# Delta rule: first inversion level as one predicated write, its quarters inside the product, and another order of work around inversion and output

## What was changed

The constants get a mask of the pairs below the diagonal. GpSimd writes the identity into all of `inv_t` early in the stage. The matrix `lt` is formed with its sign turned (`neg_beta_k`), so ScalarE's copy of a step needs no factor. Level 0 of a quarter is then one predicated write of `lt` into `inv_t` and one transpose into `inv`, in place of a transpose, a multiplication by the mask, a subtraction from the identity and a transpose. Quarters 0 to 2 are listed behind the score pairs that stand between the chunks of the last block of the qkv product. The decays and the exponential of the reach are listed in the block before. Behind the product, the convolution is split into its first tap and its Silu, the last block's eviction is ScalarE's, and steps, convolutions and gate chunks are listed in another order. At the stage's end ScalarE calls a square root on a spare tile ahead of the squares of the second chunk, and the last two gate chunks are taken behind the gating of the first heads.

```diff
     after = (p[:, None] > p[None, :]).astype(np.float32)
-    gdn = np.concatenate([upto, after, np.ones((P, P), np.float32), pairs[:, :, 1].reshape(P, -1), pairs[:, 5:, 0].reshape(P, -1)],
+    gdn = np.concatenate([upto, after, np.ones((P, P), np.float32), pairs[:, 0, 0], pairs[:, 1:, 1].reshape(P, -1),
+                          pairs[:, 5:, 0].reshape(P, -1)],
                          axis=1)
...
                                rate=GDN_H, reach=2 * GDN_H, neg_in=GDN_H, norms=2 * TT * GDN_H, inv_norms=2 * TT * GDN_H,
-                               beta_k=TT * GDN_H, o_scale=TT * GDN_H, ba_t=SEQ).items():
+                               beta_k=TT * GDN_H, neg_beta_k=TT * GDN_H, o_scale=TT * GDN_H, ba_t=SEQ).items():
             gdn_t[name] = stage_const[:, first:first + cols]
...
         gdn_under = {(b + 2, 2): [("after_conv", 2 * b), ("after_conv", 2 * b + 1)] for b in range(qkv_blocks - 2)}
-        for p in range(4):
-            gdn_under.setdefault((qkv_blocks - 2, p), []).append(("decay", p))
-        gdn_under[qkv_blocks - 1, 0] = [("reach", 0)]
-        for n in range(6):
-            gdn_under.setdefault((qkv_blocks - 1, 1 + n // 2), []).append(("score", n))
+        gdn_under.setdefault((qkv_blocks - 2, 0), []).extend([("decay", 0), ("decay", 1)])
+        gdn_under.setdefault((qkv_blocks - 2, 1), []).extend([("decay", 2), ("decay", 3)])
+        gdn_under.setdefault((qkv_blocks - 2, 2), []).append(("reach", 0))
+        for q in range(3):
+            gdn_under.setdefault((qkv_blocks - 1, 1 + q), []).extend([("score", 2 * q), ("score", 2 * q + 1), ("invert", q)])
...
         last = 2 * qkv_blocks - 4
-        gdn_after = [("score", 6), ("score", 7), ("invert", 0), ("conv", last), ("gate", (0, 0)), ("conv", last + 1), ("evac", 0),
-                     ("gate", (0, 1)), ("after_conv", last), ("gate", (0, 2)), ("after_conv", last + 1), ("conv", last + 2),
-                     ("step", 0), ("step", 1), ("step", 2), ("conv", last + 3), ("gate", (0, 3)), ("step", 3), ("after_conv", last + 2),
-                     ("step", 4), ("step", 5), ("after_conv", last + 3), ("gate", (1, 0)), ("step", 6), ("step", 7), ("step", 8),
+        gdn_after = [("score", 6), ("score", 7), ("invert", 3), ("conv", last), ("conv", last + 1), ("evac", 0), ("gate", (0, 0)),
+                     ("silu", last), ("silu", last + 1), ("gate", (0, 1)), ("after_conv", last), ("step", 0), ("step", 1),
+                     ("conv", last + 2), ("gate", (0, 2)), ("after_conv", last + 1), ("step", 2), ("step", 3), ("silu", last + 2),
+                     ("conv", last + 3), ("gate", (0, 3)), ("after_conv", last + 2), ("step", 4), ("step", 5), ("silu", last + 3),
+                     ("gate", (1, 0)), ("after_conv", last + 3), ("step", 6), ("step", 7), ("step", 8),
                      ("gate", (1, 1)), ("step", 9), ("step", 10), ("step", 11), ("gate", (1, 2)), ("step", 12), ("step", 13),
...
+                pool.wait_ge(S["ident_loaded"], 16)
+                see["gdn_ones_set"].up(pool.tensor_copy(heads(gdn_t["inv_t"]), ident[:, :].rearrange("p (a i) -> p a i", a=1)
+                                                        .to_broadcast([P, TT * GDN_H, P])))
                 see["gdn_g_ready"].take(pool)
...
-                def invert(_):
-                    pe.wait_ge(S["gdn_s_taken"], 8)
+                def invert(q):
+                    if q == 3:
+                        pe.wait_ge(S["gdn_s_taken"], 8)
...
+                see["rstd_ready"].take(act)
                 see["gdn_z_ready"].take(act)
...
+                tapped = {}
+                def tap_last(u):
+                    see["tp_ready"].take(act)
+                    for c in range(2):
+                        last = act.activation(conv[:, u % 2 * BANK + c * SEQ:u % 2 * BANK + (c + 1) * SEQ],
+                                              bank(tp, (see["tp_ready"].n - 1) % 2, c * SEQ, SEQ), ACT.Copy, scale=tap(GDN_CONV - 1, 2 * u + c))
+                    see["turned_hi"].up(last)
+                    tapped[u] = see["tp_ready"].n
+                def silu(u):
+                    cols = slice(u % 2 * BANK, (u % 2 + 1) * BANK)
+                    act.wait_ge(S["tp_free"], 2 + tapped[u])
+                    see["gdn_conv_done"].up(act.activation(conv[:, cols], conv[:, cols], ACT.Silu))
+                def evac_last(_):
+                    wait_evacuated(act, qkv_g, blocks - 2)
+                    wait_block(act, qkv_g, blocks - 1)
+                    for tok in range(TT):
+                        last = act.activation(gdn_t["block"][:, tok * BANK:(tok + 1) * BANK], acc_of(qkv_g, blocks - 1, 0, tok), ACT.Copy,
+                                              scale=rstd[:, tok:tok + 1])
+                    last.then_inc(S["dve_evac"], 1)
                 def after_conv(u):
...
                             act.wait_ge(S["tp_ready"], y_read[t - 4])
-                        see["gdn_y_ready"].up(act.activation(gdn_t["y"][:, q * BANK:(q + 1) * BANK], bank(mx, t % 2), ACT.Copy, scale=-1.0))
+                        see["gdn_y_ready"].up(act.activation(gdn_t["y"][:, q * BANK:(q + 1) * BANK], bank(mx, t % 2), ACT.Copy))
                     if t >= 2:
...
                 gate_chunk((3, 1))
+                act.activation(warm[:, :], eps[:, :], ACT.Sqrt)
                 for hp in range(pairs):
...
                 gate_chunk((3, 2))
-                gate_chunk((3, 3))
                 for h in range(GDN_H):
+                    if h == 2:
+                        gate_chunk((3, 3))
                     if h >= 2:
...
                         step.up(dve.tensor_tensor(beta_k, beta_k, r_k, ALU.mult))
+                        step.wait(dve)
+                        step.up(dve.tensor_scalar(gdn_t["neg_beta_k"], beta_k, -1.0, None, ALU.mult))
                         see["gdn_q_scaled"].up(dve.tensor_scalar(inv_norms[:, 0:of_tokens], inv_norms[:, 0:of_tokens], GDN_DK ** -0.5, None,
...
                             last = dve.scalar_tensor_tensor(out=gdn_t["lt"][:, h * P:(h + 1) * P], in0=bank(mx, 0, c * P, P),
-                                                            scalar=beta_k[:, h:h + 1], in1=decays[:, c * P:(c + 1) * P],
+                                                            scalar=gdn_t["neg_beta_k"][:, h:h + 1], in1=decays[:, c * P:(c + 1) * P],
                                                             op0=ALU.mult, op1=ALU.mult)
...
-                def invert(_):
-                    for q in range(4):
-                        y, inv = part("y", q), part("inv", q)
-                        see["gdn_s_taken"].wait(dve)
-                        step.up(dve.transpose(y, part("lt", q)))
-                        step.wait(dve)
-                        step.up(dve.tensor_tensor(heads(y), heads(y), four_of(3 * P), ALU.mult))
-                        step.wait(dve)
-                        step.up(dve.tensor_tensor(heads(inv), ident[:, :].rearrange("p (a i) -> p a i", a=1).to_broadcast([P, 4, P]), heads(y),
-                                                  ALU.subtract))
-                        step.wait(dve)
-                        see["gdn_pairs_ready"].up(dve.transpose(part("inv_t", q), inv))
+                def invert(q):
+                    if q == 0:
+                        see["gdn_ones_set"].take(dve)
+                    see["gdn_s_taken"].wait(dve)
+                    step.up(dve.copy_predicated(heads(part("inv_t", q)), four_of(3 * P).bitcast(U32), heads(part("lt", q))))
+                    step.wait(dve)
+                    see["gdn_pairs_ready"].up(dve.transpose(part("inv", q), part("inv_t", q)))
...
                 steps = dict(after_conv=after_conv, decay=lambda n: None, reach=reached, score=score, invert=invert, conv=convolve,
-                             step=step_of, gate=gate_chunk, evac=lambda n: scaled_evac(qkv_g, blocks - 1, block_t, BANK))
+                             step=step_of, gate=gate_chunk, evac=lambda n: None, silu=lambda n: None)
                 for i in range(1, blocks):
...
                     see["gdn_o1_taken"].up(dve.tensor_tensor(o1[:, cols], gdn_bank(hp), o1[:, cols], ALU.add))
-                gate_chunk((3, 2))
-                gate_chunk((3, 3))
                 see["gdn_o_root"].take(dve)
...
                 gated(1)
+                gate_chunk((3, 2))
                 for h in range(GDN_H):
-                    if h + 2 < GDN_H:
+                    if h >= 2 and h + 2 < GDN_H:
                         gated(h + 2)
...
                     lo_part(inner_t, 2 * h, lambda k: ROWS["gdn_o"] + k % 2)
+                    if h == 1:
+                        gate_chunk((3, 3))
+                    if h < 2:
+                        gated(h + 2)
                 residual(out_g, 1.0)
...
```

(8 more changed lines are left out.)

## The computation

```python
def gdn_mixer(h, w_in, conv_w, a_log, dt_bias, norm_g, w_out):
    qkv, gate, b_raw, a_raw = jnp.split(h @ w_in, [...], axis=-1)
    qkv = silu(causal_depthwise_conv(qkv, conv_w))          # 4 taps
    q, k, v = split into 8 heads; q, k l2-normalised
    beta = sigmoid(b_raw)
    g = -exp(a_log) * softplus(a_raw + dt_bias)
    # per chunk, G = cumsum(g), decay[i, j] = exp(G_i - G_j):
    L = strict_lower((beta * k) @ k.T * decay)
    A = I + L
    sol = triangular_solve(A, [beta * v, beta * k * exp(G)])
    attn = lower(q @ k.T * decay)
    v_new = u - w @ state
    o = (q * exp(G)) @ state + attn @ v_new
    o = rmsnorm(o, norm_g) * silu(gate)
    return o @ w_out
```

## Baseline

| | before |
|---|---|
| median of three runs | 2008.83 us |
| time of the profiled execution | 2013.93 us |
| its span | 2012.2 us |
| TensorE busy (PE) | 1926.9 us, 96% |
| VectorE busy (DVE) | 1218.6 us, 61% |
| ScalarE busy (ACT) | 989.9 us, 49% |
| GpSimd busy (POOL) | 64.2 us, 3% |
| granted TensorE clock | 0.984 |

### One profiled run, no edit

The page is one execution under the profiler, slowest core; times in us unless marked ns, Lnnn a source line. Parts: engine busy times, 40 slices in busy tenths (PEclk is TensorE's granted clock), DMA queues, the critical chain, the costliest instruction groups (busy, mean ns, idle before and its releaser), DMA issues.

```text
span 2012.2 us, 26368 instructions
## 1 busy us (share of the span) xinstructions
PE 1926.9 (96%) x9384; PEld 1615.0 (80%) x9384; DVE 1218.6 (61%) x1668; ACT 989.9 (49%) x1482; POOL 64.2 (3%) x94
## 2 busy tenths in 40 slices
PE   9999989999999999899999999978989999989998
PEld 7888777888788887688888887868878788878886
DVE  5554785555555568655555567887556556655564
ACT  5444665544544455654444446633355543334444
POOL 1000000000000000000000001010000012100000
PEclk9999999999999999899999999989989999999999
DMA  7555434665585553256565555422135543336453
GB/s 225 188 183 186 124 115 144 188 187 188 184 258 188 187 181 130 76 180 189 186 206 161 177 179 173 140 80 64 52 102 167 163 151 116 105 114 209 150 186 115
DMA packets 215891, 316.88 MB, mean 157 GB/s; under 512 B 16658, under 2 KB 115208, under 8 KB 215536
## 3 DMA queue, kind: packets, MB, share of 16 engines
q1 hardware_dynamic: 212704, 306.76, 48.7%
q0 software_dynamic: 3024, 8.75, 1.3%
q10 hardware_dynamic: 64, 0.02, 0.0%
HBM read 314.41 MB, written 3.16 MB: 158 GB/s over the span
## 4 chain that ended last, share of the span: by engine, by line
PE 86%; DVE 8%; ACT 4%; issue 1%; DMA 0%; SPq 0%; DVEq 0%; ACTq 0%
PE acc L780 50%; PE acc L785 24%; PE tp L740 3%; DVE w_lo L2071 2%; PE tp L1215 1%; PE tp L906 1%; PE mx L1215 1%; DVE arena L2563 1%; ACT w_hi L1433 1%; DVE arena L2316 1%; PE mx L1354 1%; PE mx L1355 1%; DVE x L2143 1%; PE mx L1270 0%; PE mx L1096 0%
## 5 line engine op out<-in xcount | busy, mean ns | idle before, releaser
L2071 DVE TENSOR_TENSOR w_lo<-w_raw,w_hi 128x1024 fp32r<-128x1024 f32 (+1 forms) x589 | 712.7, 1218 | 519.5 <-ACT w_hi L1433 517.7
L1433 ACT ACTIVATE w_hi<-w_raw 128x1024 fp32r<-128x1024 f32 (+1 forms) x589 | 612.8, 1047 | 564.1 <-PE acc L785 544.7
L780 PE MATMUL acc<-w_hi,norm_hi 128*128 128x512 f32 x1488 | 475.9, 401 | 4.1 <-DVE norm_lo L2090 3.5
L780 PE MATMUL acc<-w_hi,norm_lo 128*128 128x512 f32 x1488 | 461.9, 392 | 0.0
L785 PE MATMUL acc<-w_lo,norm_hi 128*128 128x512 f32 x1488 | 397.0, 389 | 0.0
L780 PEld LDWEIGHTS acc<-w_hi,norm_lo 128*128 128x128 f32 x1488 | 281.7, 190 | 60.2
L785 PEld LDWEIGHTS acc<-w_lo,norm_hi 128*128 128x128 f32 x1488 | 279.2, 188 | 58.5
L780 PEld LDWEIGHTS acc<-w_hi,norm_hi 128*128 128x128 f32 x1488 | 274.1, 191 | 59.5 <-issue 3.1
L780 PE MATMUL acc<-w_hi,inner_hi 128*128 128x512 f32 (+1 forms) x864 | 267.7, 391 | 6.6 <-DVE inner_lo L2090 5.1
L780 PE MATMUL acc<-w_hi,inner_lo 128*128 128x512 f32 (+1 forms) x864 | 263.2, 386 | 0.0
L785 PE MATMUL acc<-w_lo,inner_hi 128*128 128x512 f32 (+1 forms) x864 | 227.3, 385 | 0.0
(11 more groups left out here) (308 smaller groups left out, 1345.6 us busy)
## 6 DMA issues: line engine op xcount, KB each, us to landing
w_raw<-in_ffn_w_gu SPq DMA_DIRECT2D x352, 256.0 KB, 3.0
w_raw<-in_ffn_w_down SPq DMA_DIRECT2D x88, 512.0 KB, 4.5
w_raw<-in_pool_w_in SPq DMA_DIRECT2D x64, 512.0 KB, 3.6
w_raw<-in_gdn_w_in SPq DMA_DIRECT2D x48, 512.0 KB, 4.0
w_raw<-in_pool_w_out SPq DMA_DIRECT2D x32, 512.0 KB, 4.2
w_raw<-in_mla_w_in SPq DMA_DIRECT2D x26, 512.0 KB, 3.6
w_raw<-in_gla_w_in SPq DMA_DIRECT2D x24, 512.0 KB, 3.6
w_raw<-in_diff_w_in SPq DMA_DIRECT2D x24, 512.0 KB, 4.4
```

What stands on the lines that cost most here:

```text
L780: pe.matmul(acc_of(g, i, part, tok, 0, w), t[:, tile * SEQ + tok * P:tile * SEQ + (tok + 1) * P], b_hi, start=t is hi and k + kk == 0, sto ...
L1433: act.activation(slot(w_hi, g, i, p, 0, n), slot(w_raw, g, i, p, 0, n), ACT.Copy).then_inc(S["rounded"], 1)
L2071: dve.tensor_tensor(slot(w_lo, g, i, p, 0, n), slot(w_raw, g, i, p, 0, n), slot(w_hi, g, i, p, 0, n).bitcast(F32), ALU.subtract).then_inc( ...
```

## Forecast, written ahead of the run

TensorE bounds the whole span, but VectorE holds it up where the change acts. About 26 us of waits and slow clock, less some 10 us given back, net 16 us: 1993 us, range 1984 to 2003.

## On the chip

Run time went down by 0.85%.

The kernel after took 1993.83 us, the median of four runs (1993.36 to 1994.11), against 2008.94 us before, the median of four (2008.31 to 2014.24). The ratio is 0.9915, with a 95% interval of 0.9903 to 0.9928.

What follows compares the result with a forecast made beforehand.

Steps and rivals of the forecast that it cites:

- the output: Before the output's first turn: 4.7 us of waiting, ended by the gating, now ahead of the weight splits; some 2 us clock.
- The wait ahead of the scores: Before the score matmuls: 3.2 us to win, ended by ScalarE's exponential, which now runs earlier, with 1.5 us of clock.
- The three quarters between the scores: Inversion's first level between score matmuls: 4.3 us of VectorE work roughly fills about 4.1 us free; each predicated write 0.73 us.
- the way to a slower kernel: Last qkv product: quarters delay weight splits, TensorE starves, its clock drops, time becomes 2017 us; chance of slower 0.03.
- 26 us of waits and slow clock: Sum of what can be won before the inversion steps, before the scores and before the output's first turn: about 26 us.
- gave back 10 of them: Convolutions and weight splits stay on VectorE, which then limits that stretch, so some 10 us of the gain are lost.
- the standing still before the inversion: Before the inversion steps: 12.5 us of TensorE standing still and about 2.5 us of slow clock can be won.
- the 4.7 us of the gating: Within TensorE's 16.6 us idle before the turning matmuls: waits ended by VectorE's own work, 4.7 and 2.1 us.

## Looking back

### Why the prediction was right, and where its steps missed

The forecast was 1993 us, 16 us less than before; measured were 1993.83 us and a ratio of 0.9915 (0.9903 to 0.9928), 15 us by the medians. The total and the direction held.

The main cause of the measured outcome is that TensorE no longer stands still between the last scores and the inversion's first step. That gap went from 25.4 us to 8.1 us, and with the 4.9 us that the scores became longer it is 12.4 us of a stage that is 20.4 us shorter in the traces. It was VectorE's queue that held TensorE there: with the eviction of the product's last block (two operations of 0.70 us) put back on VectorE the way to the last inversion matmul grew by 1.3 us, and with the four operations put back for each quarter of the first level, in the new order, the stage grew by 6.9 us.

The second cause is the output, forecast at 4.7 us of waiting and 2 us of slow clock, 6.7 us together. It gave 7.3 us (46.1 to 38.8 us from the last product with the state to the next stage's weights), and 5.7 us when this part alone was added to the kernel before. The mechanism had a second half, though. The forecast put the whole wait down to the gating standing behind the splits of weights. In the trace of before, ScalarE first loads the square root's table behind the last square:

```profile
1475.28 1.28 ACT L1969 ACT_TABLE_LOAD   x1
```

and only then come, on the chain of waits, VectorE's two splits:

```profile
1477.86 2.36 DVE w_lo L2071 x2
```

From the end of the squares to the first gating are 5.4 us before and 0.9 us after. Of these 4.5 us the load, which the kernel after has ahead of the squares, makes 1.3, and the way from the root to the gating 3.2. The two edits were not run apart.

The predicated write and the new order of work depend on each other. In the old order the write alone made the stage 3.0 us shorter, where its chain is 5.7 us shorter; in the new order taking it away costs 6.9 us. The new order without it gains 6.3 us up to the last inversion matmul, and both together 13.1 us (138.0 to 124.9 us from the last sum of squares). The forecast did not divide the gain so. Of the order, only the eviction was run by itself; which of its other parts carries the rest is not shown.

Three steps missed:

- The wait ahead of the scores, forecast to give 3.2 us and 1.5 us of clock, gave 0.9 us (29.4 to 28.5 us). The scores no longer wait for ScalarE's exponential, but the decays, which now come two at a time, wait 2.3 us for theirs. It is the same chain in another place: in both traces ScalarE's Silu waits 2.86 us for VectorE's convolution, and a table load of 1.28 us and the exponential follow. The slow clock has moved too: before, the first 16 score matmuls took 3.63 us, after, the last 16 took 3.50 us, where the other groups of 16 take 1.95 to 2.05.
- The three quarters between the scores were to fill VectorE's free time. They filled more than that: the scores took 20.6 us instead of 15.7, with 5.1 us of TensorE's waiting put down to VectorE. That is in part what the forecast named as the way to a slower kernel, the quarters holding TensorE up inside the product. The quarters were also longer than reckoned: the four writes took 4.1 us in place of 2.9, since the first took 1.86 us. With all four quarters behind the product the scores took 14.8 us, and the stage was as long (207.2 us against 206.8). Hiding them in the product is worth nothing here; making them shorter is.
- The forecast listed 26 us of waits and slow clock and gave back 10 of them, since VectorE would be the limit. VectorE is the limit there, but 10 was too much: 20.4 us came in the stage of the traced executions, and 20.5 us when the kernel was traced again. Term by term, the standing still before the inversion gave 17.3 us where 15 were forecast, the wait ahead of the scores 0.9 in place of 4.7, the output 7.3 in place of 6.7, and the longer scores took 4.9 back in place of 10; the steps took 0.2 more.

The forecast also named the 4.7 us of the gating among the waits between the product and the inversion. That wait stands at the output, at 1481.57 us of the trace of before; the sum takes it only there, so the sum is not hurt.

That the medians met 16 us so closely is partly luck: the stage's net was 4 us more than forecast, and the earlier stages hid about as much. The spans of the two traced executions differ by 19.9 us, and the medians by 15.1. The traced execution of before was a long one (2013.93 us, with a median of 2008.94), and both traced executions of after came to the stage's last sum of squares at 1289.5 and 1290.1 us, as late as that one (1290.0 us). Three variants with the same code up to there came at 1285.5, 1285.1 and 1283.7 us. So some 4 to 5 us of the stage's gain are missing from the medians, it seems because the kernel after ran its earlier stages in the longer way in both traces, and by their times in all eight runs. That most runs of before had the shorter way is argued from their times; they have no trace. Nor is it shown that the change has no part in it: the variant with the four operations ran in both ways by its times (1993.6 to 1995.9 us three times, 2000.7 and 2001.5 us), but the kernel after was never seen in the shorter one. Why one kernel keeps to one way is open.

### What to carry to other kernels

Where the engine that everybody waits for stands still, find whose queue it is that holds it, and shorten that queue. Here the same VectorE work put elsewhere in a full queue moved the wait from one matmul to another and gained nothing (206.8 against 207.2 us for the stage), while 1.4 us of work more on it, in the new order, cost 1.3 us. The shorter chain and the order that starts its consumers earlier were worth more together (13.1 us up to the end of the inversion) than each alone (3.1 and 6.3 us). Compare by stretches between fixed points of two traces before believing a difference of 5 us in whole times.

### What the runs showed of the hardware

The same instructions ran for different times behind the same wait, by the clock. In a stage that the change does not touch, TensorE starts again at 213 us after a wait. The chain of waits gives start us and length us; first the kernel after, then the variant with all quarters behind the product.

```profile
213.62 3.77 PE mx L961 x8
217.40 3.71 PE acc L785 x8
221.11 1.71 PE acc L790 x4
222.82 2.04 PE acc L785 x8
```

```profile
213.45 1.99 PE mx L961 x8
215.44 3.18 PE acc L785 x8
218.62 1.35 PE acc L790 x4
219.97 1.83 PE acc L785 x8
```

These four take 11.2 us in the first and 8.4 us in the second. The stretches of 5 us show the granted clock (0.79, 0.50, 0.69 in the first, 1.00, 0.66, 1.00 in the second); 0.50 is the lower level, 1.2 GHz of 2.4:

```profile
210.00:215.00 5.00, 3.73 (x13) 2.56 (x13) 4.54 (x7) 1.33 (x2) 0.00 (x0) 0.79 0.45 129
215.00:220.00 5.00, 5.00 (x12) 3.46 (x11) 4.02 (x8) 2.40 (x3) 0.00 (x0) 0.50 0.22 82
220.00:225.00 5.00, 5.00 (x17) 3.93 (x16) 0.72 (x1) 4.97 (x5) 0.00 (x0) 0.69 0.36 105
```

```profile
210.00:215.00 5.00, 3.73 (x17) 2.76 (x16) 4.71 (x7) 1.16 (x2) 0.00 (x0) 1.00 0.47 140
215.00:220.00 5.00, 5.00 (x16) 3.73 (x15) 4.38 (x8) 3.69 (x4) 0.00 (x0) 0.66 0.19 72
220.00:225.00 5.00, 5.00 (x23) 4.12 (x23) 2.25 (x3) 4.76 (x5) 0.00 (x0) 1.00 0.36 105
```

That is 2.9 us (11.23 less 8.35) of the 4.4 us by which these two executions differ at the stage. In all eight traces the first of these groups goes with the time at which the stage is reached: it took 3.77 or 3.78 us in the four executions that came to the last sum of squares at 1289.5 to 1291.3 us, and 1.99 us in the four that came at 1283.7 to 1285.5 us. How much is lost there differs: in the second trace of the kernel after the four groups took 9.9 us.

The first predicated write of the kernel after took 1.86 us, the other three 0.73 to 0.75. In the timeline it starts right behind a GpSimd operation:

```profile
1324.36 1.26 POOL L669 TENSOR_TENSOR arena<-arena,stage_const 128x512 f32<-128x512 f32 x1 [89.52 <-DVE arena L2649]
1324.38 1.86 DVE L2661 COPY_PREDICATED arena<-stage_const,arena 128x512 f32<-128x512 uint32 x1
```

GpSimd's ends at 1325.62 and VectorE's at 1326.24, 0.62 us later; where VectorE started first, at 1336.31 us, its write took 0.73 us and GpSimd's operation 1.79. The Trainium skill, "SBUF — State Buffer", section "Who interferes with whom", says that a VectorE instruction with two inputs in SBUF contends with a GpSimd instruction that reads SBUF, and that the later one blocks; the trace agrees, with these numbers.

The decays' new wait of 2.3 us holds one load of an activation table, which ScalarE's timeline in the kernel after shows between a Silu and an exponential:

```profile
1300.40 0.63 ACT L1878 ACTIVATE arena<-arena 128x512 f32<-128x512 f32 x1 [2.86 <-DVE arena L2596]
1301.05 1.28 ACT L1916 ACT_TABLE_LOAD   x1
1302.34 1.09 ACT L1916 ACTIVATE arena<-mx 128x512 f32<-128x512 f32 x2
```

From the end of one function to the start of the next are 1.31 us. The Trainium skill, "ScalarE: Activation LUTs", section "What ACT_TABLE_LOAD costs", gives about 1283 ns for the load, which agrees with 1.28 us, and another 1380 ns for a drain, which this place does not show; the measurement decides here.
